# Experts' sum kept transposed, with the gathered rows as TensorE's loaded operand

## What was changed

The sum is kept as features by tokens: in the product of a step the row buffer's v is the loaded operand, in eight blocks of 128 features, and `diag`, now 128x64, is the moving one. `acc` starts from the transposed own tokens and the transposed folds of the projection (`kept_t`). The rows that the norm needs are made apart in two PSUM banks (`own_rows`), from own rows loaded by DMA, with the norm's weights loaded to all partitions (`GR`). The residual is added inside the folds `wo{k}_t`. In the tail the copy and transposes are gone; the sum of squares comes from one product with ones, and its root scales the gate's input after the fold.

```diff
@@ sync
                 elif n == BY_MIXED[1]:
                     sp.wait_ge(s_x2l, 4)
-                    sp.wait_ge(s_xi_moved, 1)
+                    sp.wait_ge(s_kept, 1)
                     sp.wait_ge(*ps.is_full(("q_t", 0, 1)))
...
+            for n in (U_WQ + 1, BY_SPARE[0], U_WQ + 4, U_WQ + 5, LAST):
+                unit(n)
+            sp.wait_ge(*ps.is_full("pv"))
+            for half in range(2):
+                sp.dma_start(XROW[half * CHUNK:(half + 1) * CHUNK, :], ins["x"][OWN:SEQ, :]).then_inc(s_rows, 16)
+            sp.dma_start(GR[:], ins["gain_ffn"].broadcast_to([P, D])).then_inc(s_rows, 16)
+            for n in (*BY_KEYS, U_WQ + 6, U_WQ + 7, *BY_MIXED):
                 unit(n)
@@ gpsimd
-                if j == H_ROW:
-                    pool.wait_ge(s_h0_used, 1)
+                if j == GAIN_ROW:
                     for g in range(2):
-                        pool.wait_ge(*ps.was_read(f"gain{g}"))
+                        pool.wait_ge(*ps.was_read(f"h{g}"))
@@ tensor
             def add_t(k):
-                fold_t(f"wo{k}_t", 5 + k).then_inc(*ps.made(f"wo{k}_t"))
+
+                pe.wait_ge(*ps.was_read(f"wo{k}"))
+                pe.wait_ge(*ps.is_free(f"wo{k}_t"))
+                o = ps.at(f"wo{k}_t")
+                mm(o[:, 0:P], ident[:], XI[:, 2 * k:2 * k + 2, :].rearrange("p d t -> p (d t)"), start=True, stop=False)
+                for i in range(2):
+                    last = mm(o[:, i * CHUNK:(i + 1) * CHUNK], R[buffer(5 + k)][:, i * P:(i + 1) * P], dup[:, 0:CHUNK],
+                              start=False, stop=(i == 1))
+                last.then_inc(*ps.made(f"wo{k}_t"))
+
+            def kept_t():
+
+                for g in range(2):
+                    pe.wait_ge(*ps.all_read(PSUM_RING + g))
+                    mm(acc[g][:, 0:UC], ident[:], XI[:, 4 * g:4 * g + 4, :].rearrange("p d t -> p (d t)"), start=True, stop=False)
+                for d in range(ND):
+                    last = mm(acc[d // 4][:, d % 4 * CHUNK:(d % 4 + 1) * CHUNK],
+                              R[buffer(5 + d // 2)][:, d % 2 * P:(d % 2 + 1) * P], dup[:, 0:CHUNK], start=False, stop=False)
+                last.then_inc(s_kept, 1)
+
+            def own_rows(g):
+
+                pe.wait_ge(*ps.is_free(f"h{g}"))
+                for k in (2 * g, 2 * g + 1):
+                    pe.wait_ge(*ps.was_read(f"wo{k}"))
+                mm(ps.at(f"h{g}")[:], dup[:], R2[g][:], start=True, stop=False).then_inc(s_hmade, 1)
+                pe.wait_ge(s_rows, 48)
+                mm(ps.at(f"h{g}")[:], ident[:], XROW[:, g * SEQ:(g + 1) * SEQ], start=False, stop=True).then_inc(*ps.made(f"h{g}"))
...
             halves("wo3", U_OUT + 3, M2, ND // 2)
+            own_rows(0)
             pe.wait_ge(s_x2l, 2)
             halves(("wq", 0, 0), U_WQ, X2, 0, ND // 2)
             add_t(3)
...
-            pe.wait_ge(s_xi_moved, 1)
-            for g in range(2):
-                pe.wait_ge(*ps.all_read(PSUM_RING + g))
-                for half in range(2):
-                    for d in range(4):
-                        last = mm(acc[g][half * CHUNK:(half + 1) * CHUNK, d * P:(d + 1) * P], XI[:, 4 * g + d, :], ident[:],
-                                  start=(d == 0), stop=False)
-            for g in range(2):
-                for k in (2 * g, 2 * g + 1):
-                    pe.wait_ge(*ps.was_read(f"wo{k}"))
-                mm(acc[g][:], dup[:], R2[g][:], start=False, stop=True).then_inc(s_hmade, 1)
...
+            own_rows(1)
+            kept_t()
             for side in range(2):
                 query(1, 0, side)
-            for g in range(2):
-                pe.wait_ge(s_h0, g + 1)
-                last = mm(acc[g][:], ident[:], H0[:, g * SEQ:(g + 1) * SEQ], start=True, stop=False)
-            last.then_inc(s_h0_used, 1)
...
-                    for half in range(2):
-                        last = mm(acc[half][:], diag[j % DIAGS][:], row[j % RING][:, D + half * SEQ:D + (half + 1) * SEQ],
-                                  start=False, stop=(j == PAIRS - 1))
-                        if half or j == PAIRS - 1:
-                            last.then_inc(s_val, 1)
+                    for d in range(ND):
+                        last = mm(acc[d // 4][:, d % 4 * CHUNK:(d % 4 + 1) * CHUNK], row[j % RING][:, D + d * P:D + (d + 1) * P],
+                                  diag[j % DIAGS][:], start=False, stop=(j == PAIRS - 1 and d % 4 == 3))
+                    last.then_inc(s_val, 1)
...
-            for g in range(2):
-                pe.wait_ge(s_acc_d if g else s_acc_a, 1)
-                for d in range(4):
-                    last = nc.tensor.transpose(acc[g][:, d * CHUNK:(d + 1) * CHUNK],
-                                               H[0:CHUNK, (4 * g + d) * P:(4 * g + d + 1) * P], ident[0:CHUNK, 0:CHUNK])
-                last.then_inc(s_ht, 1)
...
             halves("g0", U_GATE, X2, ND // 2)
+            pe.wait_ge(*ps.is_free("ssq"))
+            pe.wait_ge(s_sum_t, 1)
+            mm(ps.at("ssq")[:, 0:CHUNK], ones[:, 0:P], sum_t[:], start=True, stop=True).then_inc(*ps.made("ssq"))
@@ vector
+            def gate_scaled(k):
+                dve.wait_ge(*ps.is_full(f"g{k}_t"))
+                V_.tensor_tensor(Z[k][:], ps.at(f"g{k}_t")[:, 0:P].rearrange("p (d t) -> p d t", d=2),
+                                 gate_rstd[:].unsqueeze(1).broadcast_to([P, 2, CHUNK]), ALU.mult).then_inc(s_z, 1)
...
+            gate_scaled(0)
+            gate_scaled(1)
+            gated(0)
+            gate_scaled(2)
+            gated(1)
+            gate_scaled(3)
+            gated(2)
+            gated(3)
```

More of the change, by code:

```diff
@@ L81 @@
 FOUND = TOPK // 2
-RING, DIAGS, H_ROW, VALUE_ROW = 6, 4, 3, 4
+RING, DIAGS, GAIN_ROW, VALUE_ROW = 6, 4, 5, 4
 PARTED = 2
@@ L105, in plan @@
             b = self.next % ring
+            if name is None:
+                self.next = b + 1
+                continue
             self.jobs[name] = (b, self.uses[b])
@@ L184, in build @@
     row = [at(f"expert_row{j}", [P, 2 * D], a + 8 * KB * j) for j in range(RING)]
-    H0, H = at("h_mixed", [P, D], a + 8 * KB * H_ROW), at("h", [P, D], a + 8 * KB)
+    GR, XROW = at("gain_rows", [P, D], a + 8 * KB * GAIN_ROW), at("x_own_rows", [P, D], a + 8 * KB * GAIN_ROW + 4 * KB)
     b = room(20)
@@ L205, in build @@
     QT, rest = at("peer_q_t", [P, 4, CHUNK], c + 8 * KB), at("rest", [P, 2, NKEYS], c + 9 * KB)
-    diag = [at(f"diag{j}", [P, P], c + 10 * KB + j * KB // 2) for j in range(DIAGS)]
-    Z = [at(f"ple_gate{j}", [P, 2, CHUNK], c + (8 + j) * KB) for j in range(2)]
+    diag = [at(f"diag{j}", [P, CHUNK], c + 10 * KB + j * KB // 4) for j in range(DIAGS)]
+    Z = [at(f"ple_gate{j}", [P, 2, CHUNK], c + 8 * KB + j * KB // 2) for j in range(4)]
     value = at("ple_value_t", [P, ND, CHUNK], c + 12 * KB)
-    XI, HS = at("x_own_t", [P, ND, CHUNK], c + 14 * KB), at("h_final_squares_t", [P, ND, CHUNK], c + 14 * KB)
+    HS = at("h_squares_t", [P, ND, CHUNK], c + 14 * KB)
     raw_at = cursor[0]
@@ L241, in build @@
     QG, Q2 = own("gla_q", [P, NP, CHUNK]), own("gla_q_scaled", [P, NP, 2, CHUNK])
-    XO = own("x_own_gained_t", [P, ND, CHUNK])
-    XI_IN = at("x_own_t_in", [P, ND, CHUNK], cursor[0])
+    XI = own("x_own_t", [P, ND, CHUNK])
     QL = at("att_q_low", [P, HP, P], cursor[0], F32R)
@@ L266, in build @@
     iota = own("iota", [P, NCAND])
+    ssq_half, sum_t, gate_rstd = own("own_ssq", [P, 2]), own("h_ssq_t", [P, CHUNK]), own("gate_rstd", [P, CHUNK])
     final, table_probe = own("final_rstd", [P, CHUNK]), own("table_probe", [P, 1])
@@ L284, in build @@
     ps.plan(early, len(bank))
-    late = ["wo0", "wo1", "wo0_t", "wo2", "wo1_t", "wo3", "wo2_t", ("wq", 0, 0), ("wq", 0, 1), "wo3_t",
-            ("q_t", 0, 0), ("q_t", 0, 1), ("sc", 0), "gain0", "gain1", "value"]
+    late = ["wo0", "wo1", "wo0_t", "wo2", "wo1_t", "wo3", "wo2_t", "h0", ("wq", 0, 0), ("wq", 0, 1), "wo3_t",
+            ("q_t", 0, 0), ("q_t", 0, 1), None, ("sc", 0), "h1", "value"]
     for r in range(1, ROUNDS):
         late += [("q_t", r, 0), ("q_t", r, 1), ("sc", r)]
-    ps.plan(late + ["g0", "g1", "g2", "g3", "g0_t", "g1_t", "g2_t", "g3_t", "final"], PSUM_RING)
+    ps.plan(late + ["g0", "ssq", "g1", "g2", "g3", "g0_t", "g1_t", "g2_t", "g3_t", "final"], PSUM_RING)
     s_xt, s_x, s_gain, s_rank, s_small = [sem(f"x_t_loaded{d}") for d in range(ND)], \
@@ L297, in build @@
         sem("w_ple_loaded"), sem("p_loaded")
-    s_h0, s_h0_used = sem("h_mixed_copied"), sem("h_mixed_used")
-    s_xi_moved, s_hmade = sem("x_own_moved"), sem("h_made")
+    s_rows = sem("own_rows_loaded")
+    s_kept, s_hmade = sem("h_kept"), sem("h_made")
+    s_sq_t, s_sum_t, s_gate_rstd, s_z = sem("h_squared"), sem("h_ssq_made"), sem("gate_rstd_made"), sem("ple_gate_scaled")
+    s_zv = sem("ple_gate_valued")
     s_raw = [sem(f"raw_loaded{j}") for j in range(len(raw))]
@@ L303, in build @@
```

(113 more changed lines are left out.)

## The program it belongs to

```python
h = h + jnp.concatenate([o_gla, o_att], axis=-1) @ w_out[i]
h = h + peer_ffn(rms_norm(h, norm_ffn[i]), peer_wq[i], peer_subkeys[i], peer_u[i], peer_v[i])
gate = jax.nn.sigmoid(rms_norm(h, norm_ple[i]) @ w_ple_gate[i])
h = h + (p[i] @ w_ple[i]) * gate
...
return rms_norm(h, final_norm)
```

```python
act = jnp.einsum('thkd,td->thk', u_tab[e], xb).astype(jnp.float32)
hid = (gate * jax.nn.gelu(act, approximate=False)).astype(xb.dtype)
return jnp.einsum('thk,thkd->td', hid, v_tab[e])
```

## Where the time went without the edit

| | before |
|---|---|
| median of 3 runs | 379.46 us (379.27 to 379.9) |
| profiled execution, time | 382.18 us |
| profiled execution, span | 380.3 us (cores 375.5 to 380.3) |
| TensorE matmul busy | 311.6 us, 82% |
| VectorE busy | 244.0 us, 64% |
| ScalarE busy | 128.4 us, 34% |
| GpSimd busy | 104.6 us, 27% |
| DMA | 104.52 MB, mean 275 GB/s |

### Profiler output for the unedited kernel

One profiled execution on the slowest core, in us unless ns is written; L12 is line 12 of the kernel. 1 busy time (PEld: TensorE's weight loads), 2 busy tenths in 40 slices (PEclk: granted clock), 3 DMA queues, 4 the chain that ended last, 5 costly groups with the idle time before them and its releaser, 6 DMA issues.

```text
span 380.3 us, 4604 instructions; the slowest of 8 cores (375.5 to 380.3 us)
## 1 busy us (share of the span) xinstructions
PE 311.6 (82%) x1588; PEld 216.3 (57%) x1588; DVE 244.0 (64%) x679; ACT 128.4 (34%) x241; POOL 104.6 (27%) x106
## 2 busy tenths in 40 slices
PE   4987799999999998997767897567995586665795
PEld 2766688989999998782223463222751232222284
DVE  1535676695645474945778546975769866887514
ACT  3457555823735352420030000213010303330063
POOL 3110660450000000333223413335233432333004
PEclk9799989999999999999868999999999989999998
DMA  7999853736599966999999999999999999999600
GB/s 122 282 335 317 279 199 112 215 119 247 137 303 309 338 245 202 295 327 336 330 342 333 337 330 345 326 341 327 334 336 337 331 341 327 346 330 324 226 2 28
DMA packets 18406, 104.52 MB, mean 275 GB/s; under 512 B 2512, under 2 KB 3664, under 8 KB 6992
## 3 DMA queue, kind: packets, MB, share of 16 engines
q0 software_dynamic: 9504, 67.11, 52.5%
q1 hardware_dynamic: 8880, 37.12, 31.0%
HBM read 103.96 MB, written 0.26 MB: 274 GB/s over the span
## 4 chain that ended last, share of the span: by engine, by line
PE 39%; DMA 31%; DVE 16%; SPq 5%; ACT 4%; issue 3%; POOL 1%; DVEq 0%; POOLq 0%
DMA expert_row<-uv,expert 23%; PE bank L826 7%; DVE expert_row L1446 6%; DMA w_raw<-weights 5%; PE bank L563 4%; PE bank L564 4%; PE bank L565 4%; PE bank L575 3%; PE bank L576 3%; DMA expert_row<-uv,last_expert_parts 3%; DVE diag L1451 2%; PE bank L586 2%; SPq L407 1%; DVE hit L1424 1%; SPq L428 1%
## 5 line engine op out<-in xcount | busy, mean ns | idle before, releaser
L826 PE MATMUL bank<-expert_row,diag 128*128 128x512 f32 x256 | 129.0, 638 | 50.8 <-DVE diag L1451 50.3
L826 PEld LDWEIGHTS bank<-expert_row,diag 128*128 128x128 f32 x256 | 46.5, 198 | 124.4 <-issue 122.9
L524 POOL DMA_INDIRECT expert_row<-uv,expert x62 | 65.2, 1052 | 135.5 <-PE bank L826 113.4
L1446 DVE SCALAR_TENSOR_TENSOR expert_row<-expert_row,xf 128x1024 f32<-128x1024 f32 x64 | 78.3, 1223 | 28.4 <-DMA expert_row<-uv,expert 28.1
L1067 ACT ACTIVATE gelu<-acts 128x1 f32<-128x1 f32 x64 | 13.0, 203 | 152.0 <-DVE expert_row L1446 151.8
L1451 DVE TENSOR_SCALAR diag<-dup,gelu,gate 128x128 f32<-128x128 f32 x64 | 26.5, 415 | 27.0 <-ACT gelu L1067 26.3
L563 PE MATMUL bank<-w_high,xg_t_high 128*128 128x256 f32 x128 | 36.7, 287 | 0.0
L564 PE MATMUL bank<-w_low,xg_t_high 128*128 128x256 f32 x128 | 36.2, 283 | 0.0
L565 PE MATMUL bank<-w_high,xg_t_low 128*128 128x256 f32 x128 | 36.2, 283 | 0.0
L1121 DVE TENSOR_TENSOR w_low<-w_raw,w_high 128x2048 fp32r<-128x2048 f32 x11 | 25.0, 2288 | 10.2 <-ACT w_high L888 10.2
L888 ACT ACTIVATE w_high<-w_raw 128x2048 fp32r<-128x2048 f32 x14 | 26.6, 1909 | 11.9 <-PE bank L565 6.7
(11 more groups left out here) (253 smaller groups left out, 511.5 us busy)
## 6 DMA issues: line engine op xcount, KB each, us to landing
w_raw<-weights SPq DMA_DIRECT2D x20, 1024.0 KB, 8.7
x_t<-x_t SPq DMA_DIRECT2D x8, 256.0 KB, 9.6
x_rows<-x SPq DMA_DIRECT2D x4, 512.0 KB, 15.8
w_raw_mixed<-weights SPq DMA_DIRECT2D x2, 1024.0 KB, 8.4
w_raw<-weights SPq DMA_DIRECT2D x4, 256.0 KB, 8.3
w_ple<-w_ple SPq DMA_DIRECT2D x2, 512.0 KB, 5.9
keys_t<-keys_t SPq DMA_DIRECT2D x1, 1024.0 KB, 4.9
w_raw_row<-weights SPq DMA_DIRECT2D x1, 1024.0 KB, 10.7
```

The costliest lines, as they stand in the source:

```text
L524: nc.gpsimd.indirect_dma_start(row[j % RING][:], None, ins["uv"], bass.IndirectOffsetOnAxis(ap=expert[:, j:j + 1], axis=0)).then_inc(s_row ...
L826: last = mm(acc[half][:], diag[j % DIAGS][:], row[j % RING][:, D + half * SEQ:D + (half + 1) * SEQ], start=False, stop=(j == PAIRS - 1))
L1446: V_.scalar_tensor_tensor(out=u, in0=u, scalar=1.0, in1=XF[:], op0=ALU.mult, op1=ALU.mult, accum_out=acts[:, j:j + 1]).then_inc(s_dot, 1)
```

## Measured

Slower: a run takes 17.0% more time than it did.

The changed kernel took 444.57 us (443.42 to 445.5, 4 runs) against 379.37 us (378.13 to 379.9, 4 runs): 1.1698 times, with a 95% interval of 1.1669 to 1.1727, or 65 us more. The prediction was 382.5 us, with a range up to 385.0 us.

The account below looks back on a forecast made before the run. DMA was taken to bound the kernel from about 146 us to the last gather. About 3.5 us lost before the loop, nothing in it and 0.2 us gained in the tail gave plus 3.3, trimmed to 3: 382.5 us, range 378.6 to 385.0.

Parts of the forecast that it names:

- What bounds the loop: Loop over experts: DMA-bound; 16 short matmul instructions per expert cost 1.84 us against 1.85 us before, so no change.
- The new loads of own rows and norm weights: Ahead of the gathers, 142 to 146.5 us: 1 MB of loads fits where queues are 31% busy, costing nothing.
- The start of the gathers: Before the loop: two 128x512 products ahead of the last fold, 1.85 us less 1.07 us absorbed, plus folds: about 1.2 us later.
- The hole in the transfers: Before the first gather: second mixed load waits for the kept sum, near 156 us; queues empty some 2 us more.
- The rival: Early gathers: third to fifth skip the copied-row wait and make good the gap, giving 378.5 us; chance of faster 0.25.
- The tail gains 0.2 us: After the loop: dropped copies and transposes bring gate products 0.5 us forward; added steps leave about 0.2 us gained.

## Review

### Why the prediction was wrong

**What bounds the loop: wrong, and the main cause.** Some 60 of the 65 us come from TensorE running the loop at half its clock. The prediction took the loop for bound by DMA, and priced a step's sixteen short matmul instructions (64 moving columns) at 1.84 us, as much as the four long ones (512 columns), so "nothing". The price is right at full clock: with only the short form put into the kernel before, three steps on end took 5.52 us. But in the changed kernel, after a pause of TensorE of 2.34 us, the granted clock fell to half at about 172 us and stayed there for the whole loop. A step then costs 3.41 us, above the roughly 3.15 us in which DMA brings its 1 MB (1.05 million bytes) of rows at 333 GB/s, and each group of queries between the steps costs 3.41 us too. Two steps had run by then. The other 62 and 8 groups of queries at 3.41 us are 239 us of the 248 us from 173 to 421 us; the products with the keys (3.4 us) and waits of TensorE (3.4 us) make up most of the rest. DMA, at 333 GB/s in the loop before, went down to 259 GB/s: the gathers, which wait until a step has used its buffer, waited 168.7 us for that, against 113.4 us before.

**Why it stays low.** The kernel before has such pauses too. Its clock fell behind one of 2.46 us and stayed full through another of about 2 us, so not every pause lowers it. But where it fell, it was back within some 4 us of products with 512 moving columns, and its mean over the loop was 0.95. With 64 moving columns against a 128x128 operand loaded anew for each, TensorE was busy 238.60 of 241.20 us and the clock stayed at 0.50. It came back only behind the loop, with the gate products of 256 columns. With the long form of a step's product put back alone the changed kernel took 384.62 us. With the short form alone in the kernel before it took 442.07 us. With two products of 256 columns added to each step of the changed kernel, which is more work, it took 402.51 us, and the clock returned. That last run separates the clock from the cost of the products themselves. A single burst of sixteen such products raised the clock on every core, and on one it held through some 32 us of short products, until a pause of 1.73 us. What in the short form fails to raise it, the few moving columns or the many loads between them, was not separated.

At 3.41 us a step TensorE is also the slowest engine, so the loop runs at its pace, and nothing else in the loop raised the clock. The Trainium skill, "TensorE: Matmul & The Clock Gate", Part 1, says that "the default state is throttled, and activity releases the throttle". The fall after a pause agrees with it (2.34 us of pause here, then 0.50). The release doesn't, if activity is read as the profile's busy time: nearly 240 us of it brought no return. Here the measurement decides.

The prediction had a part of the evidence before it. It saw TensorE's clock at 0.95 in the loop and never asked what kept it up. It priced the short products from queries that ran in an unbroken stretch at full clock, and moved that price into a loop with pauses. That short products don't raise a fallen clock stood in none of its rows; the runs showed it.

**The new loads of own rows and norm weights (1 MB) fit in free time: right as far as it shows.** The queues were 100% full between 142 and 146.5 us instead of 31%, and the first gather came only 0.27 us later.

**The start of the gathers, 1.2 us later because of two long products ahead of the last fold: too large.** It was 0.27 us. The products of the last fold were 0.35 us late, since TensorE came to the two products earlier, at 142.11 us, and its wait of 1.07 us in the kernel before took up most of the rest.

**The hole in the transfers: right in its cause and in what it costs, too small in its length.** The prediction saw that the second load of gate weights would wait for the kept sum, and expected the queues empty for some 2 us more. The load went out near 155 us instead of within 3.21 us of the first; no byte moved from 152 to 156 us, where the queues had been full before, and some 5 us went empty in all. DMA moved 221 instead of 299 GB/s from 146.5 to 162 us. 78 GB/s over 15.5 us are 1.2 MB, or 3.6 us at 333 GB/s, against about 3.5 us predicted together with the later start. With the long form put back alone, where DMA bounds the loop again, the kernel stayed 4 us above the kernel before (ratio 1.0106, interval 1.0074 to 1.0139), against 3.0 to 3.3 us predicted for everything. That the hole makes up most of these 4 us is argued from the windows; the load wasn't moved forward by itself.

**The rival, that the third to fifth gathers, no longer held back, make it good: no.** The third went out later (157.80 instead of 157.17 us). The fourth to sixth did go out earlier (the fourth at 159.01 instead of 161.64 us), but the queues were full from 158 us on in either kernel.

**The tail gains 0.2 us: wrong sign.** From the last product of the loop to the first gate product it went from 1.32 to 0.94 us, 0.38 instead of 0.5 us gained. But from there on the changed kernel is slower: the time from the loop's end to the end of the span went from 17.8 to 20.8 us. The low clock outlasts the loop (0.50 from 420 to 424 us, 1.00 from 428 us on) and makes up most of that. With the long form back, at full clock, the tail took 18.3 us, so the new order itself costs about 0.5 us, by one profile of each kernel.

The spans of the slowest cores add up: the loop ended 58.4 us later (362.46 to 420.87 us), the hole included, and the tail is 3.0 us longer, which are the 61.4 us between 380.3 and 441.7 us. The 65 us are between the medians; the profiled execution of the kernel before took 382.18 us, more than its median.

### What to carry to other kernels

Read the granted clock of the stretch in which a TensorE product is to be changed, and price the new form at both clocks: if at half clock it would be the slowest engine, ask what would raise the clock once it has fallen. Busy time alone is no safeguard: products of 256 and 512 moving columns brought the clock back here, and the 64-column ones of the loop never did. When a wait is moved, look at what else stands behind it in the same queue: one load that waited for a later sum left the DMA queues empty for some 5 us, and with the loop bound by DMA the kernel stayed 4 us slower.

### What the runs showed of the hardware

- TensorE's clock behaves as a state with memory: the same 64-column products ran at 1.00 for some 32 us after a burst of 256-column ones, and at 0.50 for some 240 us without it, with TensorE busy in either case.
- A pause of 1.73 us was followed by a fall in one case; pauses of 2.34, 2.46 and 2.53 us in three others. In the kernel before one of about 2 us, from 236 to 238 us, was not.
- Adding 126 products of 256 columns to the changed kernel made it 42 us faster.
